# Odd attention: the mask added by TensorE, heads taken in pairs by VectorE, exponentials read from PSUM

## What was changed

In the units of `PAIRED` TensorE puts a second product onto the diagonal block of the scores: the identity times `hidden`, a block that holds 0 where the key is allowed and 1e30 where it is not. The queries are scaled by -SCALE, so that the minimum of what PSUM holds is the negated maximum. VectorE takes it for two heads in one reduction, writes no masked scores, and copies the transposed probabilities of two heads in one instruction; ScalarE makes no such copies in these units, and its exponentials read the scores in PSUM. The two heads of a pair share one PSUM bank, and both are transposed together. The rows of the forget gate are exchanged to fit the sign, and ScalarE makes `hidden` once at the start. The other attention units keep their instructions.

```diff
+PAIRED = range(48, 80)
 def by_scalar(u):
-    return u % 4 == 1 and (UNITS[u][0] == "loc" or UNITS[u][0] == "fox" and UNITS[u][1] == 1)
+    return u % 4 == 1 and u not in PAIRED and (UNITS[u][0] == "loc" or UNITS[u][0] == "fox" and UNITS[u][1] == 1)
...
+        hidden = causal[:, 0, P:2 * P]
+        def pair_scores(u):
+            p, nk = u // 2, UNITS[u][3]
+            bank = p % 2 if u < TWO_BANKS else (0, 1, 6, 7)[p % 4]
+            return ps[:, bank, 0:2 * nk].rearrange("p (n k) -> p n k", n=2)
...
+            def masked_scores(u, pair):
+                def mask(n):
+                    qt, nk = UNITS[u + n][1], UNITS[u + n][3]
+                    return pe.matmul(scores(u + n)[:, qt * P:nk], ident, hidden, start=False, stop=True, skip_group_check=True)
+                for n, (lhs, keys) in enumerate(pair):
+                    pe.matmul(scores(u + n), lhs, keys[0][0], start=True, stop=False, skip_group_check=True)
+                    mm = mask(n)
+                mm.then_inc(s_sc, 2)
+            def turn_pair(u):
+                pe.wait_ge(s_exp, u + 2)
+                if u == PAIRED[0] and u < INSTANCES["a1"][0]:
+                    pe.wait_ge(s_pTsb, u - 1)
+                elif u >= PAIRED[0] + 2:
+                    pe.wait_ge(s_pTsb, u - 2)
+                for n in range(2):
+                    for t in range(UNITS[u][3] // P):
+                        mm = pe.transpose(turned_bank(u + n)[:, t * P:(t + 1) * P], prob[:, (u + n) % 4, t * P:(t + 1) * P], ident)
+                mm.then_inc(s_pT, 2)
...
-                        for k in range(len(pair[0][1])):
+                        if i in PAIRED:
+                            masked_scores(i, pair)
+                        for k in range(len(pair[0][1]) if i not in PAIRED else 0):
...
+                    u = i - 4
+                    if a <= u < b and u in PAIRED and u % 2 == 0:
...
+                        turn_pair(u)
...
-                        act.activation(prob[:, u % 4, 0:nk], masked[:, u % 4, 0:nk], ACT.Exp, bias=negmax[:, u:u + 1],
+                        act.activation(prob[:, u % 4, 0:nk], scores(u) if u in PAIRED else masked[:, u % 4, 0:nk], ACT.Exp, bias=negmax[:, u:u + 1],
...
+            copy(hidden, causal[:, 0, 0:P], scale=-1.0)
...
-                        i = spread_heads(dst, 8 * (j % 2) + 2 * m, b + m // 2, (m % 2) * T, SCALE if j < 4 else 1.0)
+                        i = spread_heads(dst, 8 * (j % 2) + 2 * m, b + m // 2, (m % 2) * T, -SCALE if j < 4 else 1.0)
...
+                    if i < b and i in PAIRED and i % 2 == 0:
+                        dve.wait_ge(s_sc, i + 2)
+                        dve.tensor_reduce(negmax[:, i:i + 2], pair_scores(i), AX, ALU.min).then_inc(s_mask, 2)
...
+                    u = i - 4
+                    if a <= u < b and u in PAIRED and u % 2 == 0:
+                        dve.wait_ge(s_pT, u + 2)
+                        dve.tensor_copy(pair_probs(u), pair_turned(u)).then_inc(s_pTsb, 2)
```

More of the change, by code:

```diff
@@ L584, in build, with turned_bank, pair_turned @@
         cmpmask = C("cmpmask").rearrange("p (q k) -> p q k", q=2)
+        hidden = causal[:, 0, P:2 * P]
[3 more added lines that the diff above has]
+            return ps[:, bank, 0:2 * nk].rearrange("p (n k) -> p n k", n=2)
+        def turned_bank(u):
+            if u in PAIRED:
+                return ps[:, 2 + u // 2 % 2, u % 2 * UNITS[u][3]:(u % 2 + 1) * UNITS[u][3]]
+            return ps[:, 2 + u % 2, :]
+        def pair_turned(u):
+            return ps[:, 2 + u // 2 % 2, 0:2 * UNITS[u][3]]
         def evacuated(g):
@@ L597, in factors, with pair_probs @@
             return mix[:, 1, 0:512]
+        def pair_probs(u):
+            if u < INSTANCES["a1"][0]:
+                buf = probT[:, u // 2 % 2, :]
+            else:
+                buf = (probT[:, 0, :], probT[:, 1, :], mix[:, 0, 0:512], mix[:, 0, 512:1024])[u // 2 % 4]
+            return buf[:, 0:2 * UNITS[u][3]]
         def turned_probs(u):
+            if u in PAIRED:
+                return pair_probs(u)[:, u % 2 * UNITS[u][3]:(u % 2 + 1) * UNITS[u][3]]
             if u < INSTANCES["a1"][0]:
@@ L605, in scores @@
         def scores(u):
+            if u in PAIRED:
+                return pair_scores(u)[:, u % 2, :]
             return ps[:, u % 2 if u < TWO_BANKS else (0, 1, 6, 7)[u % 4], :]
@@ L843, in turn_factors, with wait_scores_read, row_sums @@
                 mm.then_inc(s_fT, 1)
+            def wait_scores_read(u):
+                if u < INSTANCES["a0"][1]:
+                    if u == PAIRED[0]:
+                        pe.wait_ge(s_mask, u)
+                    elif u > PAIRED[0] + 2:
+                        pe.wait_ge(s_exp, u - 2 if u < TWO_BANKS else u - 6)
+                elif u >= INSTANCES["a1"][0] + 8:
+                    pe.wait_ge(s_exp, u - 6)
+            def masked_scores(u, pair):
[16 more added lines that the diff above has]
+                mm.then_inc(s_pT, 2)
+            def row_sums(u):
+                _, _, _, vals = unit_operands(u)
+                _, _, _, nk, col, w, g = UNITS[u]
+                wait_probs(u)
+                if u == group_units(g)[0] and g >= 2:
+                    pe.wait_ge(s_odone, g - 1)
+                for t, val in enumerate(vals):
+                    n = min(P, nk - t * P)
+                    mm = pe.matmul(ps[:, 4 + g % 2, col:col + w], turned_probs(u)[0:n, t * P:(t + 1) * P], val,
+                                   start=t == 0, stop=t == len(vals) - 1)
+                if u == group_units(g)[-1]:
+                    mm.then_inc(s_o, 1)
             def attention(name, pieces=None):
@@ L864, in attention @@
                             pe.wait_ge(s_projsb, 12)
-                        if i >= 2:
+                        if i in PAIRED:
+                            wait_scores_read(i)
+                        elif i >= 2:
                             pe.wait_ge(s_mask, i if i < TWO_BANKS + 2 else i - 2)
                         pair = [unit_operands(i + n)[:2] for n in range(2)]
-                        for k in range(len(pair[0][1])):
+                        if i in PAIRED:
+                            masked_scores(i, pair)
+                        for k in range(len(pair[0][1]) if i not in PAIRED else 0):
                             for n, (lhs, keys) in enumerate(pair):
@@ L879, in attention @@
                         turned_sums(i - 6)
+                    u = i - 4
+                    if a <= u < b and u in PAIRED and u % 2 == 0:
+                        if u == INSTANCES["a1"][0]:
+                            pe.wait_ge(s_foxk, 2)
+                        turn_pair(u)
                     u = i - 3
-                    if u == a and name == "a1":
+                    if u == a and name == "a1" and u not in PAIRED:
                         pe.wait_ge(s_foxk, 2)
-                    if a <= u < b:
+                    if a <= u < b and u not in PAIRED:
                         nk = UNITS[u][3]
@@ L897, in attention @@
                     u = i - 4
[L898 to L910, removed]
+                    if name == "a0" and a <= u < b and u not in PAIRED:
+                        row_sums(u)
+                    u = i - 6
+                    if name == "a0" and a <= u < b and u in PAIRED and u % 2 == 0:
+                        row_sums(u)
+                        row_sums(u + 1)
                     for piece in (pieces or {}).get(i - a, ()):
@@ L2143, in attention @@
                 for i in range(a, b + (6 if name == "a0" else 7)):
-                    if i < b:
+                    if i < b and i in PAIRED and i % 2 == 0:
+                        dve.wait_ge(s_sc, i + 2)
+                        dve.tensor_reduce(negmax[:, i:i + 2], pair_scores(i), AX, ALU.min).then_inc(s_mask, 2)
+                    if i < b and i not in PAIRED:
                         kind, qt, h, nk, _, _, _ = UNITS[i]
@@ L2161, in attention @@
                             invert_sums(UNITS[u][6])
-                        if not by_scalar(u):
+                        if not by_scalar(u) and u not in PAIRED:
                             dve.wait_ge(s_pT, u + 1)
                             dve.tensor_copy(turned_probs(u)[0:n, 0:w], ps[0:n, 2 + u % 2, 0:w]).then_inc(s_pTsb, 1)
+                    u = i - 4
+                    if a <= u < b and u in PAIRED and u % 2 == 0:
+                        dve.wait_ge(s_pT, u + 2)
+                        dve.tensor_copy(pair_probs(u), pair_turned(u)).then_inc(s_pTsb, 2)
                     u = i - 1
@@ L2991, in _ @@
             pool.wait_ge(s_fdve, 2)
-            pool.dma_start(foxq[65:66, :, :], mix[0:16, 0, 768:1024]).then_inc(s_caug, 16)
-            pool.dma_start(foxk[64:65, :, :], mix[0:16, 0, 0:256]).then_inc(s_caug, 16)
+            pool.dma_start(foxq[65:66, :, :], mix[0:16, 0, 0:256]).then_inc(s_caug, 16)
+            pool.dma_start(foxk[64:65, :, :], mix[0:16, 0, 768:1024]).then_inc(s_caug, 16)
             first_difference(1)
```

## What the kernel has to compute

```python
h = x @ w_in_odd[li]
qf, kf, vf, fl = _split(h, ODD_SPLITS)
mix = forgetting_attention(hd(qf), hd(kf), hd(vf), fl, fox_f_bias[li]) @ w_out_odd[li]
...
def forgetting_attention(q, k, v, f_logit, f_bias):
    qf = q.astype(jnp.float32) * (HEAD_DIM ** -0.5)
    log_f = jax.nn.log_sigmoid(f_logit.astype(jnp.float32) + f_bias.astype(jnp.float32))
    c = jnp.cumsum(log_f, axis=1).transpose(0, 2, 1)
    ...
        mask = pos[None, :] <= tq[:, None]
        s = jnp.einsum('bqhd,bshd->bhqs', qb, kf) + cq[..., None] - c[:, :, None, :]
        p = jax.nn.softmax(jnp.where(mask, s, -jnp.inf), axis=-1)
        return jnp.einsum('bhqs,bshd->bqhd', p, vf)
```

## Where the time went without the edit

| | |
|---|---|
| time, median of 3 runs | 1352.73 us (1351.6 to 1353.11) |
| the profiled execution's own time, and its span | 1355.96 us, 1354.3 us |
| TensorE, VectorE, ScalarE busy share of the span | 98%, 47%, 18% |
| scores of a1, first and last about | 460 us, 490 us |
| 480 to 490 us: TensorE, VectorE, ScalarE busy | 9.95, 7.12, 6.77 us of 10 |

### Its profile

How to read it: one execution, slowest core, us unless ns; L and a number is a source line. 1 busy time by engine, 2 the same in 40 slices (tenths; PEclk the granted TensorE clock), 3 DMA queues, 4 the chain that set the end, 5 groups by cost and what they waited for, 6 DMA issues and landing times.

```text
span 1354.3 us, 18984 instructions
## 1 busy us (share of the span) xinstructions
PE 1330.4 (98%) x7306; PEld 823.3 (61%) x7306; DVE 641.7 (47%) x1224; ACT 243.1 (18%) x573; POOL 89.1 (7%) x114
## 2 busy tenths in 40 slices
PE   9999999999999999999999999999999999999996
PEld 8677575786747856586686675744444444444433
DVE  1226589877862257977979263421221222212213
ACT  2135311211102450120123162100000000000002
POOL 1116500000000120000000100000000000000001
PEclk9997999999999999999999999999999999999999
DMA  9931154565453414676574405399999999999994
GB/s 381 354 109 65 64 205 178 219 237 216 183 197 150 157 45 190 236 292 263 221 276 168 158 34 216 147 421 419 421 421 413 422 421 421 422 420 421 421 421 195
DMA packets 51006, 359.53 MB, mean 265 GB/s; under 512 B 5888, under 2 KB 6096, under 8 KB 8432
## 3 DMA queue, kind: packets, MB, share of 16 engines
q1 hardware_dynamic: 45248, 324.60, 59.5%
q0 software_dynamic: 5392, 32.05, 6.6%
q10 hardware_dynamic: 288, 1.80, 0.3%
HBM read 356.88 MB, written 1.05 MB: 264 GB/s over the span
## 4 chain that ended last, share of the span: by engine, by line
PE 82%; DVE 7%; issue 1%; ACT 1%; DVEq 0%; ACTq 0%
PE ps L1470 13%; PE ps L980 13%; PE ps L971 11%; PE ps L1499 7%; PE ps L1395 7%; PE ps L1448 7%; PE ps L953 5%; PE ps L794 4%; PE ps L799 2%; PE ps L873 2%; PE ps L892 1%; PE ps L831 1%; PE ps L1355 1%; PE ps L1224 1%; PE ps L1241 1%
## 5 line engine op out<-in xcount | busy, mean ns | idle before, releaser
L2698 DVE TENSOR_TENSOR masked_and_probs<-ps,gate_rows 128x512 f32<-128x512 f32 x52 | 33.5, 686 | 152.4 <-PE ps L1499 152.4
L794 PE MATMUL ps<-xT,ring 128*128 128x256 f32 x432 | 94.7, 380 | 0.8 <-DVE xT L1992 0.8
L1448 PE MATMUL ps<-masked_and_probs,probT 128*128 128x512 f32 x208 | 94.4, 594 | 1.0 <-DVE masked_and_probs L2698 1.0
L1395 PE MATMUL ps<-masked_and_probs,mix_rows 128*128 128x256 f32 (+1 forms) x416 | 93.0, 376 | 0.0
L1395 PEld LDWEIGHTS ps<-masked_and_probs,mix_rows 128*128 128x128 f32 x416 | 75.0, 190 | 28.8 <-issue 19.6
L971 PEld LDWEIGHTS ps<-xT,ring 128*128 128x128 f32 x768 | 87.8, 192 | 3.8 <-issue 3.8
L1607 ACT ACTIVATE qk_tiles<-ps 64x256 f32<-64x256 f32 (+3 forms) x84 | 39.2, 468 | 278.0 <-PE ps L971 241.8
L794 PEld LDWEIGHTS ps<-xT,ring 128*128 128x128 f32 x432 | 81.5, 190 | 12.3 <-ACT xT L1595 1.0
L971 PE MATMUL ps<-xT,ring 128*128 128x128 f32 x768 | 88.7, 275 | 0.0
L980 PE MATMUL ps<-ring,qk_tiles 128*128 128x512 f32 x192 | 85.2, 592 | 0.0
L953 PE MATMUL ps<-ring,xT 128*128 128x512 f32 x192 | 83.8, 593 | 0.0
(11 more groups left out here) (469 smaller groups left out, 2260.8 us busy)
## 6 DMA issues: line engine op xcount, KB each, us to landing
ring<-in_stream SPq DMA_DIRECT2D x200, 1024.0 KB, 8.6
qk_tiles<-in_stream SPq DMA_DIRECT2D x46, 1024.0 KB, 20.3
v_rows<-in_ada POOLq DMA_DIRECT2D x12, 1024.0 KB, 5.1
qk_tiles<-in_ada POOLq DMA_DIRECT2D x12, 1024.0 KB, 5.2
vec_rows<-in_stream SPq DMA_DIRECT2D x12, 1024.0 KB, 17.2
con<-in_stream SPq DMA_DIRECT2D x12, 1024.0 KB, 18.2
y_rows<-in_stream SPq DMA_DIRECT2D x12, 1024.0 KB, 19.7
par<-in_stream SPq DMA_DIRECT2D x12, 1024.0 KB, 20.8
```

The lines of the kernel that those rows point to most:

```text
L794: mm = pe.matmul(ps[0:n, bank, off:off + T], w[:, kk, col:col + n], src[:, k, :], start=bank not in started, stop=k == KT - 1, skip_group_ ...
L1395: mm = pe.matmul(ps[:, 5 + kk // 2, kk % 2 * 2 * P:kk % 2 * 2 * P + width], h2[:, t, k * P:(k + 1) * P], select[:, t, 0:width], start=t == ...
L1448: mm = pe.matmul(ps[:, q, :], probT[:, buf, 256 + q // 2 * P:256 + (q // 2 + 1) * P], yslot[:, q % 2 * 512:(q % 2 + 1) * 512], start=False ...
L2698: dve.tensor_tensor(yslot[:, cols], ps[:, 5 + half, :], gaterow[:, 1, cols], ALU.mult).then_inc(ready, 1)
```

## A guess before measuring

The prediction took TensorE to set the pace in the odd layer's attention: 8 us of mask products less 4.1 us of waits, about +4 us, so 1352.73 + 4 = 1356.7 us, range 1353 to 1360.5 us.

## On the chip

The kernel now needs 0.57% more time.

The changed kernel takes 1360.28 us (median of 6 runs, 1358.91 to 1362.89) against 1352.92 us of the kernel before: ratio 1.0057, 95% interval 1.0043 to 1.0071, or 5.8 to 9.6 us slower. Its profiled execution took 1362.48 us, with a span of 1360.8 us against 1354.3 us.

What follows compares the result with a forecast made beforehand.

Steps and rivals of the forecast that it cites:

- the direction: Whole launch: slower by over 0.2%, chance 0.67; within 0.2% 0.22, faster by over 0.2% 0.11.
- the size: Whole launch: net about +4 us, from +8 us of added products less 4.1 us of waits.
- the mask product on TensorE: Odd layer's attention: one more product per head, say 0.5 us a pair, 16 x 0.5 = 8 us added.
- the relief: Odd attention: nearly all TensorE waits go, 2.6 us for copies and 1.5 us for exponentials, 4.1 us in all.
- the way to a faster kernel that the prediction named: Odd attention: half the mask products fit idle weight-loading time, costing 4 us, not 8; about 1350.5 us; faster by over 0.2% 0.11.
- the drain might even lose some: End of the odd attention: half as many hand-offs save some 2 us more, counted only towards about 1350.5 us.
- VectorE's and ScalarE's savings bring TensorE little: Odd attention: work removed from VectorE and ScalarE shortens only the waits in which TensorE stood for them, 4.1 us.
- The range: Whole launch: predicted time between 1353 and 1360.5 us.
- The likeliest case: Whole launch: about 4 us slower, 1356.7 us; slower by over 0.2% had chance 0.67.

## Looking back

### Why the direction was right and the size too small

**The main cause, as forecast, is the mask product on TensorE.** The prediction said that every head gets one more product on the engine that sets the pace, 0.5 us for a pair of heads and 8 us in all. Measured are 0.445 us a pair, 7.1 us in all; the 0.53 us that the 0.5 was taken from holds, besides two score products of 0.22 us each, 0.09 us up to the row sums behind them. Put alone into the kernel before, as a product of zeros that adds nothing to the scores, it made the attention's stretch, from its first scores to the output projection, 5.43 us longer (42.89 us against 37.46); left out of the changed kernel, it made it 4.73 us shorter (39.49 against 44.22). The whole change costs 6.76 us there and 7.4 us in the time of the launch (1360.28 against 1352.92 us). The Trainium skill says, in "FP8 and Floating Point Precision" (TensorE Precision Notes), that a true float32 product takes four passes through the array; with 128 columns at 2.4 GHz an estimate by it is 4 x 128 / 2.4 = 213 ns. The trace agrees: the product behind a mask product starts 0.22 us after it, at a granted clock of 1.00.

**The step that failed is the relief: 4.1 us of waits were to go, and on balance 0.4 us went.** The prediction took the waits of TensorE's weight loads for copies (2.6 us) and for exponentials (1.5 us) as time that the change would give back. What was measured adds up to 7.1 - 2.1 + 1.7 = 6.7 us. In the steady part, up to the scores of the last of 16 pairs, 15 pairs of products cost 15 x 0.445 = 6.7 us and the stretch grew by 4.61 us, so 2.1 us of waits were covered. In the drain, from those scores to the output projection, it grew by 2.15 us: 0.45 us for the last pair's products and 1.7 us of additional waits. Two things were wrong in that term.

First, the waits were read from the rows of the weight loads, which can stand idle while the matmuls in front of them still stream: one idle mark of 0.33 us ended at 485.64 us, and the row of the score products before it ran from 484.68 for 1.03 us. In the second query tile a pair took 2.04 us with idle marks of 0.33 and 0.17 us in it, and takes 2.49 us with two products more, 0.45 us longer: in those pairs nothing was to be had. TensorE's matmuls themselves wait in five places of the kernel before, 1.7 us in all, 0.74 us of it in the drain. The other three stand where the pipeline fills and where a group of eight heads ends, and it is there that most of the 2.1 us were covered. From the timeline of TensorE in the kernel before (L873 are the scores):

```profile
470.49 0.33 PE L892 MATMUL ps<-con,masked_and_probs 128*128 128x128 f32 x1 [0.29 <-ACT masked_and_probs L1639]
...
473.03 0.61 PE L873 MATMUL ps<-qk_tiles 66*128 66x128 f32 x4
...
474.72 0.66 PE L842 MATMUL ps<-con,mix_rows 128*128 128x128 f32 x4 [0.45 <-ACT mix_rows L1607]
...
475.32 0.61 PE L873 MATMUL ps<-qk_tiles 66*128 66x128 f32 x4
476.15 0.44 PE L831 MATMUL ps<-probT,v_rows 128*64 128x128 f32 x4 [0.22 <-ACT mix_rows L1607]
```

And in the changed kernel (L895 are the scores):

```profile
473.61 0.39 PE L895 MATMUL ps<-qk_tiles 66*128 66x128 f32 x2
...
475.74 0.39 PE L895 MATMUL ps<-qk_tiles 66*128 66x128 f32 x2
```

At this group's end the scores of two pairs stood 475.32 - 473.03 = 2.29 us apart and now stand 2.13 us apart, with the two products more between them: 0.6 us covered. The longest wait there, 0.45 us, was for the row-sum factors of the finished group from ScalarE, a wait that the prediction did not count. By the same reading the way to a faster kernel that the prediction named, half of the products in those idle marks, was closed.

Second, the prediction expected that the waits would vanish, and that the drain might even lose some, since the pairs keep their distance in the loop. That distance is filled by the scores of later pairs, and in the drain there are none. TensorE then transposes a pair, and waits for the copy of both its heads: 0.94, 0.94 and 0.51 us, with a copy of 0.69 us, where it waited 0.39 and 0.35 us when VectorE and ScalarE copied one head each: 2.39 us against 0.74, the 1.7 us above. With the transposes put ahead of the row sums in the drain alone, the drain fell from 8.56 to 6.53 us, against 6.41 us in the kernel before.

**That VectorE's and ScalarE's savings bring TensorE little was right, but sparing VectorE did not remove the waits either.** VectorE's reduction for two heads takes 691 ns where two masking passes took 416 ns each, and 83 ns more for each minimum; its copy of two heads takes 692 ns against two of about 420 ns. ScalarE's exponential of 256 columns takes 470 ns from PSUM against 505 ns from SBUF. What covered waits was TensorE's own longer work. With the zeros added to the kernel before, VectorE and ScalarE as they were, the weight loads' waits for copies into `mix_rows` fell from 2.6 to 0.8 us; with the mask products left out of the changed kernel, VectorE's savings kept, the waits for VectorE's copies were 7.4 us, against 3.3 us in the kernel before:

```profile
PEld ps L864 <- DVE mix_rows L2255: 4.2, 8, 1.2
PEld ps L864 <- DVE probT L2255: 3.2, 6, 1.2
```

With the mask products left out, the stretch was 39.49 us, 2.03 us longer than in the kernel before, 1.77 us of it in the drain. With the transposes first in the drain as well, it was 37.46 us, as before the change. So the savings gained the stretch nothing.

**The range held, at its edge, and in part by luck:** it ended at 1360.5 us, and the product, set 0.9 us too high, made up for some of the relief, set 3.7 us too high. The likeliest case, 4 us slower, was about half of what came. The time of the launch alone would not have told the terms apart, since it varies by several microseconds between runs; the stretch in the traces does.

### What to carry to other kernels

Moving work to TensorE to spare VectorE could pay only where TensorE waits, and that is read from the distance between the same instructions of two turns of the loop, not from the idle marks of its weight loads. If the mask has to go there, its form matters: with mask and identity in bfloat16 the product cost 0.085 instead of 0.22 us, and the stretch was 40.87 instead of 44.22 us. Work taken in larger portions lengthened the drain at the end of the stage, 8.18 us without the mask products against 6.41 us, as nothing covers a hand-off there; with another order than in the steady part it was 6.15 us.

### What the runs showed of the hardware

A product of 128 columns in bfloat16 between float32 products cost more than its own start distance of 0.06 us (483.10 to 483.16 us): the float32 product behind it took 0.05 us longer (483.16 to 483.64 is 0.48 us, where 482.67 to 483.10 is 0.43 us), and the mean over a pair is 0.085 us a product. The Trainium skill, in "TensorE: Matmul & The Clock Gate" (Back-to-back issue gap), gives 134 cycles, 56 ns at the full clock, for one matmul of 128 columns by itself, and about 81 ns in a stream in which each has its weight load. The trace agrees in size with both, the start distance of 0.06 us and the cost of 0.085 us; but this stream is float32 for the most part, and the cost includes the slower float32 product, so the second agreement may be chance. The groups of instructions of the kernel with the bfloat16 product, with busy time and mean ns of one behind the bar:

```profile
L893 PE MATMUL ps<-con 128*128 128x128 bf16 x32 | 7.1, 221 | 0.0
...
L893 PEld LDWEIGHTS ps<-con 128*128 128x128 bf16 x32 | 3.1, 98 | 0.4
```

And those of the changed kernel:

```profile
L892 PE MATMUL ps<-con 128*128 128x128 f32 x64 | 12.3, 273 | 0.0
...
L892 PEld LDWEIGHTS ps<-con 128*128 128x128 f32 x64 | 10.9, 190 | 0.9
```

In float32 it is two instructions and two weight loads of 190 ns, in bfloat16 one instruction and one load of 98 ns. ScalarE's exponentials were shorter from PSUM than from SBUF, 470 against 505 ns for 256 columns and 363 against 395 ns for 128, while the reading of the row sum behind each took 197 against 189 ns. The groups of the changed kernel:

```profile
L1723 ACT ACTIVATE masked_and_probs<-ps,negmax 128x256 f32<-128x256 f32 x16 | 7.5, 470 | 9.7 <-PE ps L908 7.5 <-DVE negmax L2231 2.2
...
L1723 ACT ACTIVATION_READ_ACCUMULATOR masked_and_probs<-ps,negmax 128x1 f32 x32 | 6.3, 197 | 0.0
```

and of the kernel before:

```profile
L1639 ACT ACTIVATE masked_and_probs<-masked_and_probs,negmax 128x256 f32<-128x256 f32 x16 | 8.1, 505 | 4.1 <-DVE negmax L2152 4.0
...
L1639 ACT ACTIVATION_READ_ACCUMULATOR masked_and_probs<-masked_and_probs,negmax 128x1 f32 x32 | 6.0, 189 | 0.0
```

The stretches view of the changed kernel gives, behind the length of 10 us, the busy time of TensorE's matmuls, of its weight loads, VectorE, ScalarE and GpSimd, then the granted clock, the DMA share and GB/s. By its matmul row, whose ends are modelled, TensorE fills this stretch without a gap, and VectorE and ScalarE are little over half busy. In the kernel before the same row showed 9.95 us of 10, so it had little to give:

```profile
480.00:490.00 10.00, 10.00 (x78) 8.40 (x77) 5.91 (x11) 5.35 (x21) 0.00 (x0) 1.00 0.00 0
```
